# Decoder block: h and v in rows of 272 columns, own tokens on a 64 byte line

### What does this kernel compute?

```python
mod = silu(c) @ ada_w + ada_b                  # sh1, sc1, gt1, sh2, sc2, gt2
h = rmsnorm(x, ln_mix_g) * (1 + sc1) + sh1
b_gate, c_gate, xh = split(h @ sc_in, 3)
x = x + gt1 * ((b_gate * causal_dwconv(c_gate * xh, sc_conv)) @ sc_out)
h = rmsnorm(x, ln_ffn_g) * (1 + sc2) + sh2
u, g = split(h @ ffn_up, 2)
x = x + gt2 * ((silu(causal_dwconv(u, ffn_conv)) * g) @ ffn_down)
```

### What does the change do?

The rows of h are 272 columns (1088 bytes) long, with h in columns 12 to 271, so that the own tokens begin at column 16, byte 64. In the up stage h is written two columns later than before, so that its own tokens begin there too. The rows of v are 272 columns long as well; the two shift columns stand ahead of the tokens, and what reads the sums of the v chunks in PSUM is moved by two columns. The number, the column counts and the order of the instructions stay as they are.

```diff
--- before.py
+++ after.py
@@ -33,6 +33,11 @@
 N2 = OWN + HALO
 NK = D // P
 NF = F // P
+
+
+LINE = 16
+H_ROW = 2 * HALO - (2 * HALO) % LINE + LINE + OWN
+H_AT = H_ROW - N1
 
 
 TILES = 8
@@ -182,8 +187,8 @@
         c_row = sb("c_row_sb", [1, D])
         cond = sb("cond", [P, D])
         x = sb("x", [P, NK, N1])
-        h_hi = sb("h_hi", [P, NK, N1], F32R)
-        h_lo = sb("h_lo", [P, NK, N1], F32R)
+        h_hi_rows = sb("h_hi", [P, NK, H_ROW], F32R)
+        h_lo_rows = sb("h_lo", [P, NK, H_ROW], F32R)
         h = sb("h", [P, H_RING, N1])
 
         mid_hi = sb("mid_hi", [P, NF, OWN], F32R)
@@ -209,14 +214,17 @@
 
         ROW = N1 + 4
         PAIR = 2 * N1
+        h_hi, h_lo = h_hi_rows[:, :, H_AT:H_ROW], h_lo_rows[:, :, H_AT:H_ROW]
         y_hi = mid_hi[:].rearrange("p f n -> p (f n)")[:, 0:NK * N2].rearrange("p (k n) -> p k n", n=N2)
         y_lo = mid_lo[:].rearrange("p f n -> p (f n)")[:, 0:NK * N2].rearrange("p (k n) -> p k n", n=N2)
 
 
-        V_N = N2 + 2
-        v_cols = slice(NK * N2, NK * (N2 + V_N))
-        v_hi = mid_hi[:].rearrange("p f n -> p (f n)")[:, v_cols].rearrange("p (k n) -> p k n", n=V_N)
-        v_lo = mid_lo[:].rearrange("p f n -> p (f n)")[:, v_cols].rearrange("p (k n) -> p k n", n=V_N)
+        V_SHIFTS = 2
+        V_N = V_SHIFTS + N2
+        V_AT = H_ROW - V_N
+        v_cols = slice(NK * N2, NK * (N2 + H_ROW))
+        v_hi = mid_hi[:].rearrange("p f n -> p (f n)")[:, v_cols].rearrange("p (k n) -> p k n", n=H_ROW)[:, :, V_AT:H_ROW]
+        v_lo = mid_lo[:].rearrange("p f n -> p (f n)")[:, v_cols].rearrange("p (k n) -> p k n", n=H_ROW)[:, :, V_AT:H_ROW]
 
         def ring(first, i, n):
             return work[:, (first + i) * ROW:(first + i) * ROW + n]
@@ -396,9 +404,11 @@
                 halo = 2 * HALO if stage == 0 else HALO
                 act.wait_ge(shift_made, i + 1)
                 act.wait_ge(scaled, i + 1)
-                act.activation(h_hi[:, k, 0:halo], h[:, i % H_RING, 0:halo], ACT.Identity, bias=halo_shift[:, stage, k:k + 1])
-                act.activation(h_hi[:, k, halo:n], h[:, i % H_RING, halo:n], ACT.Identity, bias=shift[:, stage, k:k + 1]
-                               ).then_inc(h_hi_made, 1)
+                at = stage * HALO
+                act.activation(h_hi[:, k, at:at + halo], h[:, i % H_RING, 0:halo], ACT.Identity,
+                               bias=halo_shift[:, stage, k:k + 1])
+                act.activation(h_hi[:, k, at + halo:at + n], h[:, i % H_RING, halo:n], ACT.Identity,
+                               bias=shift[:, stage, k:k + 1]).then_inc(h_hi_made, 1)
 
             def copy_c(k):
                 act.wait_ge(chunk_done, mixer_chunk(3 * k))
@@ -421,7 +431,7 @@
             def make_v_hi(d):
 
                 act.wait_ge(scale_made, NK + d + 1)
-                act.activation(v_hi[:, d, 0:N2], x[:, d, HALO:N1], ACT.Copy, scale=scale[:, 1, d:d + 1]).then_inc(v_hi_made, 1)
+                act.activation(v_hi[:, d, V_SHIFTS:V_N], x[:, d, HALO:N1], ACT.Copy, scale=scale[:, 1, d:d + 1]).then_inc(v_hi_made, 1)
 
             def shift_u(f):
 
@@ -569,8 +579,9 @@
                 dve.wait_ge(shift_made, i + 1)
                 dve.wait_ge(h_hi_made, i + 1)
                 for cut, by in ((slice(0, halo), halo_shift), (slice(halo, n), shift)):
-                    op = dve.scalar_tensor_tensor(out=h_lo[:, k, cut], in0=h[:, i % H_RING, cut], scalar=by[:, stage, k:k + 1],
-                                                  in1=h_hi[:, k, cut].bitcast(F32), op0=ALU.add, op1=ALU.subtract)
+                    to = slice(cut.start + stage * HALO, cut.stop + stage * HALO)
+                    op = dve.scalar_tensor_tensor(out=h_lo[:, k, to], in0=h[:, i % H_RING, cut], scalar=by[:, stage, k:k + 1],
+                                                  in1=h_hi[:, k, to].bitcast(F32), op0=ALU.add, op1=ALU.subtract)
                 op.then_inc(h_ready, 1)
 
             def split(n):
@@ -614,14 +625,14 @@
             def make_v_lo(d):
 
                 dve.wait_ge(v_hi_made, d + 1)
-                dve.scalar_tensor_tensor(out=v_lo[:, d, 0:N2], in0=x[:, d, HALO:N1], scalar=scale[:, 1, d:d + 1],
-                                         in1=v_hi[:, d, 0:N2].bitcast(F32), op0=ALU.mult, op1=ALU.subtract).then_inc(v_ready, 1)
+                dve.scalar_tensor_tensor(out=v_lo[:, d, V_SHIFTS:V_N], in0=x[:, d, HALO:N1], scalar=scale[:, 1, d:d + 1],
+                                         in1=v_hi[:, d, V_SHIFTS:V_N].bitcast(F32), op0=ALU.mult, op1=ALU.subtract).then_inc(v_ready, 1)
 
             def v_shift(i):
 
                 ks = slice(V_CHUNKS * i, V_CHUNKS * (i + 1))
-                columns = shift[:, 1, ks].rearrange("p (k n) -> p k n", n=1).broadcast_to([P, V_CHUNKS, V_N - N2])
-                return columns, v_hi[:, ks, N2:V_N], v_lo[:, ks, N2:V_N]
+                columns = shift[:, 1, ks].rearrange("p (k n) -> p k n", n=1).broadcast_to([P, V_CHUNKS, V_SHIFTS])
+                return columns, v_hi[:, ks, 0:V_SHIFTS], v_lo[:, ks, 0:V_SHIFTS]
 
             def make_v_shift_hi(i):
                 columns, hi, _ = v_shift(i)
@@ -638,11 +649,11 @@
                 u, g = 2 * f, 2 * f + 1
                 dve.wait_ge(rstd_copied, 2)
                 dve.wait_ge(chunk_done, up_chunk(g))
-                dve.tensor_tensor(t_u(f), ps[:, u, 0:N2], rstd[:, 0:N2], ALU.mult)
-                dve.tensor_copy(v_bias[:, u:u + 1], ps[:, u, N2:N2 + 1])
-                dve.tensor_copy(v_bias[:, g:g + 1], ps[:, g, N2:N2 + 1])
-                dve.tensor_tensor(v_halo_bias[:, f:f + 1], ps[:, u, N2:N2 + 1], cols[:, V_MASK:V_MASK + 1], ALU.mult)
-                dve.tensor_tensor(t_g(f), ps[:, g, HALO:N2], rstd[:, HALO:N2], ALU.mult).then_inc(rescaled, 1)
+                dve.tensor_tensor(t_u(f), ps[:, u, V_SHIFTS:V_N], rstd[:, 0:N2], ALU.mult)
+                dve.tensor_copy(v_bias[:, u:u + 1], ps[:, u, 0:1])
+                dve.tensor_copy(v_bias[:, g:g + 1], ps[:, g, 0:1])
+                dve.tensor_tensor(v_halo_bias[:, f:f + 1], ps[:, u, 0:1], cols[:, V_MASK:V_MASK + 1], ALU.mult)
+                dve.tensor_tensor(t_g(f), ps[:, g, V_SHIFTS + HALO:V_N], rstd[:, HALO:N2], ALU.mult).then_inc(rescaled, 1)
 
             def convolve(f):
 
@@ -823,7 +834,7 @@
 
             def up_product(n, o, k, tile):
 
-                cut = slice(HALO, N2) if o % 2 == 1 else slice(0, N2)
+                cut = slice(2 * HALO, N1) if o % 2 == 1 else slice(HALO, N1)
                 product(n, tile, ps[:, o % BANKS, 0:cut.stop - cut.start], h_hi[:, k, cut], h_lo[:, k, cut], k == 0, k == NK - 1,
                         tile == 0)
```

### What did one profiled run look like?

One profiled execution on the slowest core, in us unless ns is written; L12 is line 12 of the kernel. 1 busy time (PEld: TensorE's weight loads), 2 busy tenths in 40 slices (PEclk: granted clock), 3 DMA queues, 4 the chain that ended last, 5 costly groups with the idle time before them and its releaser, 6 DMA issues.

```text
span 344.3 us, 7028 instructions; the slowest of 8 cores (341.7 to 344.3 us)
## 1 busy us (share of the span) xinstructions
PE 302.6 (88%) x2426; PEld 297.8 (86%) x2426; DVE 259.1 (75%) x475; ACT 156.8 (46%) x250; POOL 3.6 (1%) x10
## 2 busy tenths in 40 slices
PE   4329586199999969988999999999999999999996
PEld 1328585199999969977999999999999999999996
DVE  1489997669999999998969999688778876534530
ACT  3323325624434425554848666546464663443300
POOL 1100000000000000001000000000000000000000
PEclk9999989779999989998999999999999999999999
DMA  6999999389999999965665899848677657675000
GB/s 157 322 338 320 340 313 285 72 242 286 318 330 328 332 331 310 327 220 158 193 176 160 224 271 244 264 139 285 225 208 241 192 171 216 226 216 149 23 27 21
DMA packets 22933, 79.20 MB, mean 230 GB/s; under 512 B 2545, under 2 KB 3697, under 8 KB 22898
## 3 DMA queue, kind: packets, MB, share of 16 engines
q1 hardware_dynamic: 22898, 78.75, 74.3%
HBM read 77.69 MB, written 1.05 MB: 229 GB/s over the span
## 4 chain that ended last, share of the span: by engine, by line
PE 71%; DVE 16%; issue 5%; ACT 2%; DMA 2%; POOLq 1%; DVEq 0%; SPq 0%; POOL 0%; ACTq 0%
PE ps L785 24%; PE ps L789 23%; PE ps L788 23%; DVE ada L505 8%; DVE w_lo L579 4%; DMA x<-x_t 2%; DVE h_lo L572 1%; ACT h_hi L400 1%; PE ps L797 1%; PE ps L810 1%; ACT w_hi L386 1%; DVE work L596 1%; DVE work L593 1%; DVE halo_shift L514 1%; POOLq L168 1%
## 5 line engine op out<-in xcount | busy, mean ns | idle before, releaser
L785 PE MATMUL ps<-h_hi,w_hi 128*128 128x258 f32 (+2 forms) x496 | 144.5, 291 | 23.4 <-DVE h_lo L572 16.2
L788 PE MATMUL ps<-h_lo,w_hi 128*128 128x258 f32 (+2 forms) x496 | 143.0, 288 | 0.0
L789 PE MATMUL ps<-h_hi,w_lo 128*128 128x258 f32 (+2 forms) x496 | 142.9, 288 | 0.0
L579 DVE TENSOR_TENSOR w_lo<-raw,w_hi 128x1024 fp32r<-128x1024 f32 x98 | 118.3, 1218 | 1.0 <-ACT w_hi L386 1.0
L785 PEld LDWEIGHTS ps<-h_hi,w_hi 128*128 128x128 f32 x496 | 96.9, 195 | 24.8 <-issue 24.8
L386 ACT ACTIVATE w_hi<-raw 128x1024 fp32r<-128x1024 f32 x98 | 102.0, 1050 | 26.6 <-PE ps L785 26.0
L788 PEld LDWEIGHTS ps<-h_lo,w_hi 128*128 128x128 f32 x496 | 97.4, 196 | 0.0
L789 PEld LDWEIGHTS ps<-h_hi,w_lo 128*128 128x128 f32 x496 | 96.8, 195 | 0.0
L785 PE MATMUL ps<-mid_hi,w_hi 128*128 128x256 f32 (+2 forms) x288 | 82.5, 286 | 3.3 <-DVE mid_lo L604 2.8
L789 PE MATMUL ps<-mid_hi,w_lo 128*128 128x256 f32 (+2 forms) x288 | 81.7, 284 | 0.0
L788 PE MATMUL ps<-mid_lo,w_hi 128*128 128x256 f32 (+2 forms) x288 | 81.6, 283 | 0.0
(11 more groups left out here) (60 smaller groups left out, 157.4 us busy)
## 6 DMA issues: line engine op xcount, KB each, us to landing
raw<-weights SPq DMA_DIRECT2D x98, 512.0 KB, 6.0
ada<-ada_t SPq DMA_DIRECT2D x48, 512.0 KB, 13.5
x<-x_t SPq DMA_DIRECT2D x4, 260.0 KB, 4.4
out_t<-work SPq DMA_DIRECT2D x8, 128.0 KB, 3.2
cols_sb<-cols SPq DMA_DIRECT2D x1, 77.5 KB, 6.3
c_row_sb<-c_row SPq DMA_DIRECT2D x1, 4.0 KB
```

The source lines that it names most:

```text
L579: dve.tensor_tensor(w_lo[:, n % SPLIT, :], raw[:, n % RAW, :], w_hi[:, n % SPLIT, :].bitcast(F32), ALU.subtract).then_inc(w_lo_made, 1)
L785: first = pe.matmul(out_cols, hi, v_hi, start=start, stop=False)
L788: pe.matmul(out_cols, hi, v_lo, start=False, stop=False)
L789: op = pe.matmul(out_cols, lo, v_hi, start=False, stop=stop)
```

### How fast was the old version?

| | |
|---|---|
| median of three runs | 346.98 us |
| profiled execution | 345.93 us, its span 344.3 us |
| busy PE / DVE / ACT | 302.6 / 259.1 / 156.8 us |
| matmuls that read h, three lines | 144.5 + 143.0 + 142.9 us |
| matmuls that read mid (y, v and mid), three lines | 82.5 + 81.7 + 81.6 us |
| split of weights, DVE / ACT | 118.3 / 102.0 us |
| chain that ended last | PE 71%, DVE 16%, issue 5% |

### What was predicted before the run?

The prediction took TensorE to set the time from 172 us on. Its one counted gain, 19 gate chunks at 0.16 us, 3.0 us in all, with nearly all kept, gave 344.0 us, range 343.2 to 345.3; faster 0.92.

### Did it help?

The kernel needs nearly the same time, 0.45% less.

Before, the kernel took 347.11 us (median of 8 runs, 346.63 to 347.99); after the change 345.79 us (344.64 to 346.45). The ratio is 0.9955, with a 95% interval of 0.9937 to 0.9974, that is 0.9 to 2.2 us less. The forecast was 344.0 us (343.2 to 345.3).

What follows compares the result with a forecast made beforehand.

Steps and rivals of the forecast that it cites:

- TensorE sets the time of the up stage, and a gain there reaches the end.: From 172 us to the end: TensorE busy 20.00 of 20 us in both up-stage windows; the down stage inherits the gain.
- A gate matmul would fall by 0.0067 us, from 0.120 to 0.1133: Up stage: 456 gate matmuls reading h would begin on a line, saving 152 x 3 x 0.0067 us = 3.0 us.
- One line is 16 cycles.: Gate against down matmul: at full clock 0.0067 us is 16 cycles of 2.4 GHz, fitting one line of sixteen columns.
- Everything else touches 17 lines before and after and keeps its rate.: All other matmuls, 260 or 258 columns of h and v: 17 lines before and still, so no gain counted.
- Reads that begin at byte 48 or 56 could cost a line more, 351.8 us.: Rival, mixer, v and value chunks: 49 chunks add 7.8 us, less 3.0 gained; called unlikely, slower given 0.04.
- VectorE can follow.: Up-stage feeders: VectorE busy 16.26 and 19.48 us per window; a chunk pair shrinks only from 5.76 to 5.60 us.

### Why was the prediction wrong: the line start alone does not buy the down stage's rate?

The main cause of the measured outcome: the gate's matmuls (256 columns of h) got faster where they begin on a 64 byte line, but only from 119.4 to 117.8 ns from start to start, not to the 113.3 ns of the down stage. Rows of h 1088 bytes apart, which begin at byte 64 and byte 0 of a stretch of 128 bytes in turn, did not keep that quick rate in any run. A gate chunk went from 2.867 to 2.826 us, where 2.88 to 2.72 was forecast, and the 19 of them gave 0.77 us instead of 3.0. The value chunks (258 columns), which were to stay as they were, gave 0.48 us more. The stretch of the up stage that reads h fell from 109.44 to 108.19 us, and the kernel from 347.11 to 345.79 us.

- *TensorE sets the time of the up stage, and a gain there reaches the end.* Right. It is busy 20.00 of 20 us in both windows after the change, and the stage's gain of 1.25 us, with 0.3 us from the mixer, fits the 1.3 us measured.
- *A gate matmul would fall by 0.0067 us, from 0.120 to 0.1133, since the only thing that differs from a down matmul is one line of 64 bytes.* This is the step that failed: it measured 0.0017 us. Its upper end was misread: 0.120 us is the mean of a pair of chunks, and within it the gate ran at 119.4 ns and the value chunk at 120.5, so they did not run at one rate. The lower end was not reached, for the two reads have another difference: down rows lie 1024 bytes apart and all begin at the same byte of a stretch of 128, while rows of h lie 1088 bytes apart and begin at byte 64 and byte 0 in turn. Read with nothing else running, 256 columns in the gate's geometry cost 117.6 to 118.3 ns, so the price belongs to how TensorE reads these rows and not to other engines. With the value chunks cut to the same aligned 256 columns, their halo left out, the 912 matmuls still took 107.92 us (118.3 ns). With, in addition, rows 1280 bytes apart that all begin at byte 64 they took 103.39 us (113.4 ns), on cores at full clock through the stage; with rows 1280 bytes apart that all begin at byte 0, 108.22 us (118.7 ns). So the quick rate is to be had in this stage, and both the distance and the start of the rows can withhold it.
- *One line is 16 cycles.* Not shown, and against the runs as a price. 113.3 and 120.0 ns are 272 and 288 cycles of 2.4 GHz, the granted clock being 1.00, but 117.8 ns, 282.7 cycles, lies between. One row read again and again cost 117.8 to 119.6 ns from four starts on a 64 byte line and 118.3 to 120.1 ns from four starts off it, so the count of lines does not give the price. And the same 48 reads of one row ran at 117.8 ns on one core and at 113.3 ns on another of the same execution. There are several steady rhythms, not two prices, and the trace of before showed one of them in the down stage.
- *Everything else touches 17 lines before and after and keeps its rate.* This term stood at nothing in the sum, and that was wrong. The value chunks of the up stage went from 2.893 to 2.868 us, 0.48 us in all, and three chunks of the mixer from 8.65 to 8.59 us, 0.27 us in all. Without them the gain would have been some 0.8 us; that the kernel gained 1.3 us, nearer to the 3.0 forecast, is luck. With the own tokens two columns off the line, in rows of 1088 bytes, a gate chunk took 2.869 us, as before, and the stage still 108.83 us: the line start is the gate's whole gain, and the value chunks' gain comes from the new distance of their rows or their new start. Which of the two is open.
- *Reads that begin at byte 48 or 56 could cost a line more, 351.8 us.* Not seen: the mixer's and the value chunks' reads begin there now and are no slower.
- *VectorE can follow.* Right, more than was needed: at 103.39 us for the stage TensorE still did 179 matmuls in 20 us without a wait.

The Trainium skill, page "TensorE: Matmul & The Clock Gate", section "Back-to-back issue gap", gives an isolated gap of N/2.4 + 2.5 ns when warm, which would be 109.2 ns for 256 columns as an estimate from that page, and says that in a real kernel the weight load and the matmul set the spacing together. The traces show 113.3, 117.8 or 120.0 ns for 256 columns in such a stream, all above the isolated gap. Its page "SBUF — State Buffer", section "Who interferes with whom", says that TensorE reads through ports of its own and waits for no one; the trace agrees, since the gate's geometry costs 118.3 ns with no other engine at work and the quick rate was reached with all of them busy.

What stays open is how the rhythm is chosen. With rows 1280 bytes apart, all beginning at byte 64, and the value chunks whole, the gate chunk took 2.824 us on the two cores that had full clock all through the stage. On the six whose clock rose within it, it took 2.737 us on five and 2.823 on one; no run isolates what tips it. Nor does any show why a row's place matters.

### What carries over to other kernels?

A rate read from one stage is a proof for another stage only if every property of the operand is the same: length and start, but also the distance between rows and what is read in between. For rows that a matmul reads many times, place them like the quick ones (here all at byte 64 of 128, rows 1024 or 1280 bytes apart; 1152 bytes cost 116.5 and 117.7 ns), though this allows the quick rate and does not ensure it, and take the price from the distance between starts, to the nanosecond, of a short group added at the end of the kernel. Take the old price from the same kind of matmul alone, not from a mean over two kinds. Value the gain by the slower rhythm (here 1.7 ns a matmul, 119.4 to 117.8) unless a run shows the quicker.

### What did the runs show that was not expected?

- The same matmuls at the same addresses run at 113.3 or 117.8 ns and keep their rate: 48 reads of one row on two cores of one execution, and the unchanged down stage, 179 or 172 matmuls in 20 us at a granted clock of 1.00.
- The rhythm can pass from one stage to the next: with rows of h 1280 bytes apart that begin at byte 64 of 128, and the value chunks whole, the five cores that ended the up stage with gate chunks of 2.737 us ran the down stage at 113.3 ns, the three with 2.82 us at 117.8. It can also change in a pause: all eight cores left a down stage at 113.3 ns, started nothing for 1.1 us, and then read the same rows at 113.3 ns on three cores and at 117.8 on five.
- Rows that begin at byte 0 of 128 had neither rate: 118.7 ns with 256-column reads 1280 bytes apart, against 113.4 ns when they began at byte 64; one row alone 118.6 or 119.6 ns.
- At full clock the stretch of the up stage that reads h is the same on all eight cores to a nanosecond (108.186 or 108.187 us after the change), whatever VectorE, ScalarE and the DMA queues do at that moment.
